# Second attention: hi/lo operands made once by the projection, exponential sums on GpSimd alone, eight-column reciprocals, three small banks

## The chip, the cores and the metric

One Trainium2 chip, one of its cores. The metric is device time in microseconds (us) of one execution of the whole program. In the names below PE is TensorE, PEld its weight loads, DVE VectorE, ACT ScalarE, POOL GpSimd, SP SyncE.

## What is computed

A two-layer decoder over 2,048 tokens plus 16 meta tokens, width 1,024. Layer 0 is a windowed attention and a mixture of experts; layer 1 is a latent attention (MLA) and a mixture of experts. The change is in layer 1's attention. Its projection and its core, cut:

```python
c = h @ w_in
q = (rms_norm(c_q, q_norm) @ w_uq).reshape(B, L, B_HEADS, B_NOPE + B_ROPE)
kv = (rms_norm(c_kv, kv_norm) @ w_ukv).reshape(B, L, B_HEADS, B_NOPE + B_V)
...
s = (jnp.einsum('bqhd,bshd->bhqs', qn, k_nope)
     + jnp.einsum('bqhd,bsd->bhqs', qp, k_pe)).astype(jnp.float32)
s = jnp.where(k_pos[None, :] <= q_pos[:, None], s, NEG_INF)
p = jax.nn.softmax(s, axis=-1).astype(v.dtype)
return jnp.einsum('bhqs,bshd->bqhd', p, v)
```

16 heads, 96 numbers per head in q and k (64 plus 32 rotary, the rotary key shared by all heads), 64 in v, causal over 2,064 keys.

## The kernel before

**Projection, `combine_and_project_b` (L1327 to L1683).** It goes over 17 tiles of 128 rows in a software pipeline of three steps. For each tile PE transposes the normalised rows (L1625), multiplies by `win` (L1632), transposes the latents (L1641), makes the keys (L1649), values (L1659) and queries (L1669), and transposes the queries of the tile before (L1681). ACT and DVE empty PSUM in turns: of the four banks of transposed queries ACT copies two (L1551) and DVE two (L1611), and behind them each copies its half of the next tile's `xT` (L1516, L1577), for which the multiplication by `win` waits. DVE also copies `cT` and the rotary key `kpeT` (L1583, L1586), for which L1649 waits. SP stores `kT` (two transfers, L1435), `kpeT`, `v` and `qT` (L1448) to HBM and loads the rows of two tiles ahead. Rows of the stores of `qT` and `kT` are 512 B long.

**Second attention, `attention_b` (L1686 to L2102).** Heads go in 8 pairs. A pair has 4 groups `g` of 4 query tiles and a group of one tile for the meta rows. The unit of work `U` is one key block against the up to 512 queries of a group: 44 units in groups 0 to 3 and one `early` unit, so 45 per pair and 360 in all. For each unit PE does, in this order: `score(U)` (for each of the two heads three fp32r products hi*hi, hi*lo, lo*hi at L2025 to L2027, and a mask product on the diagonal), the small jobs that the table `work[U]` lists, and `attend(U-2)` (L2084, fp32, two heads side by side in 64 columns each). ACT takes the exponential of both heads in one instruction of 1,024 elements (L1926) into `pT`, a ring of 4.

- Small jobs use two PSUM banks `W` in turns. A `scan` (L2041, 90 per pair, 2 per unit in the steady part) is the plain hi*hi score of one query tile, of which DVE takes the maximum (L1938); the scans run about half a pair ahead and end 22 units before the last unit. A `shift` transposes the maxima (L2053) and DVE writes them negated as row 96 of `q_hi` (L1951, L1955). A `divide` (32 in all, one per group) multiplies the summed exponentials `acc` by a matrix of ones (L2061), DVE inverts all 128x512 results (L1966) and multiplies `O` by them (L1968).
- PE waits for `emptied`, which DVE raises for every small job, before it fills a bank again (`room`).
- The sums of exponentials: POOL adds three of five units (L1880, L1882), DVE two of five for groups 1 to 3 (L1987, L1990), and POOL merges both (L1887).
- Operands: `load(p)` brings `kT` and `qT` of a pair in fp32 into `k_lo`, `q_lo`; ACT rounds them to fp32r (`raise_`, L1908), POOL subtracts in place (`lower`, L1868), in 16 pieces per pair, one pair ahead. For pair 0, SP issues `load(0)`, the four constants, then `load(1)`; PE begins when the last constant has landed.

## Time and profile before

| | |
|---|---|
| median of 3 runs | 4243.5 us (4235.46 to 4255.82) |
| the profiled execution | 4227.94 us, of which the span 4226.2 us |
| PE busy | 3541.5 us, 84% |
| DVE, ACT, POOL busy | 1985.5, 1220.5, 1547.4 us |
| granted clock, mean | 0.916 of full speed |
| projection of layer 1 | 1543 to 1932 us |
| second attention | 1932 to 3200 us |

How to read it: a stage is a stretch of the span, since a barrier stands between stages. Busy PE time is modelled and includes the time in which a product fills the array, so idle time of PE in the waits view is what PE certainly lost, and the spacing of starts is what an instruction costs.

### The profile page before, as it was taken

What the parts mean: (1) busy time and instruction counts of PE and PEld (TensorE: products, weight loads), DVE (VectorE), ACT (ScalarE), POOL (GpSimd) and SP (SyncE); (2) the same over time, 40 slices, a digit from 0 to 9 for tenths busy, and PEclk for the clock granted to TensorE, in tenths of its full rate; (3) what the DMA queues carried; (4) which work ended last, traced back from release to release, by engine and by line L of the source; (5) the groups of instructions that cost most, each with busy time, mean ns of one, the idle gap of its engine ahead of it and who ended that gap; (6) DMA issues with size and microseconds to landing.
All of it is one profiled execution on the core that took longest, in us unless ns stands there. A gap on an engine that the chain in (4) does not pass through costs nothing. (4 is left out here: it accounts for less than half of the span.)

```text
span 4226.2 us, 60080 instructions
## 1 busy us (share of the span) xinstructions
PE 3541.5 (84%) x20251; PEld 2550.4 (60%) x20252; DVE 1985.5 (47%) x4144; ACT 1220.5 (29%) x2335; POOL 1547.4 (37%) x1257
## 2 busy tenths in 40 slices
PE   7999995996999958886999999999996995999920
PEld 5676763775888845554455555555554775888810
DVE  3444444454333325443665666656653553333305
ACT  3444343221222213332232333233222221223201
POOL 2222220222344413333555655655641112444301
PEclk8999997997999979995999999999997997999965
DMA  2100103332988846764011011011003434988618
GB/s 84 33 29 26 33 22 110 120 123 78 357 299 311 304 155 171 200 163 118 8 45 43 8 45 45 6 45 45 6 11 122 129 120 159 348 304 304 215 46 323
DMA packets 370797, 540.13 MB, mean 128 GB/s; under 512 B 94863, under 2 KB 291519, under 8 KB 363312
## 3 DMA queue, kind: packets, MB, share of 16 engines
q1 hardware_dynamic: 343568, 461.28, 35.0%
q0 software_dynamic: 27040, 76.40, 4.7%
q8 instruction: 110, 1.80, 0.2%
q14 instruction: 79, 0.65, 0.0%
HBM read 399.22 MB, written 146.96 MB: 129 GB/s over the span
## 5 line engine op out<-in xcount | busy, mean ns | idle before, releaser
L1882 POOL TENSOR_TENSOR ab_acc<-ab_acc,ab_pT 128x1024 f32<-128x1024 f32 (+4 forms) x208 | 424.7, 2042 | 479.9 <-ACT ab_pT L1926 475.0
L1926 ACT ACTIVATE ab_pT<-ab_S 128x1024 f32<-128x1024 f32 (+2 forms) x360 | 322.4, 895 | 853.1 <-PE ab_S L2027 525.4
L1938 DVE TENSOR_REDUCE ab_mx<-ab_W 128x1 f32<-128x400 f32 (+4 forms) x720 | 377.1, 561 | 370.5 <-PE ab_W L2041 206.6
L2084 PE MATMUL ab_O<-ab_pT,ab_v 128*64 128x512 f32 (+4 forms) x1408 | 349.3, 574 | 0.0
L2025 PE MATMUL ab_S<-ab_q_hi,ab_k_hi 97*128 97x512 f32 (+2 forms) x720 | 317.3, 441 | 0.9 <-DVE ab_q_hi L1955 0.9
L2041 PE MATMUL ab_W<-ab_k_hi,ab_q_hi 96*128 96x400 f32 (+4 forms) x720 | 245.9, 400 | 84.8 <-DMA ab_maskT<-in_mask_bT 29.3
L1026 PE MATMUL pr_PR<-pr_wo_hi,pr_o_hi 128*128 128x512 f32 x544 | 235.1, 432 | 85.3 <-DVE pr_o_lo L896 85.3
L2025 PEld LDWEIGHTS ab_S<-ab_q_hi,ab_k_hi 97*128 97x128 f32 x720 | 141.3, 196 | 266.6 <-ACT ab_pT L1926 133.8
L1300 PE MATMUL ex_G<-ex_xT,ex_wg 128*128 128x160 f32 x2048 | 295.4, 303 | 6.0 <-DMA ex_wu<-in_moe_w_up 5.9
L1300 PEld LDWEIGHTS ex_G<-ex_xT,ex_wg 128*128 128x128 f32 x2048 | 284.6, 193 | 10.4 <-DMA ex_wu<-in_moe_w_up 6.7
L1300 PE MATMUL ex_U<-ex_xT,ex_wu 128*128 128x160 f32 x2048 | 288.6, 299 | 0.0
L1300 PEld LDWEIGHTS ex_U<-ex_xT,ex_wu 128*128 128x128 f32 x2048 | 281.7, 190 | 0.0
L2026 PE MATMUL ab_S<-ab_q_lo,ab_k_hi 96*128 96x512 f32 (+2 forms) x720 | 272.1, 378 | 0.0
L2027 PE MATMUL ab_S<-ab_q_hi,ab_k_lo 96*128 96x512 f32 (+2 forms) x720 | 270.3, 375 | 0.0
L1174 POOL DMA_INDIRECT scratch_y<-ex_y,ex_prow x64 | 64.9, 1013 | 491.3 <-issue 360.1
L1027 PE MATMUL pr_PR<-pr_wo_lo,pr_o_hi 128*128 128x512 f32 x544 | 230.6, 424 | 0.0
L1028 PE MATMUL pr_PR<-pr_wo_hi,pr_o_lo 128*128 128x512 f32 x544 | 229.5, 422 | 0.0
L2041 PEld LDWEIGHTS ab_W<-ab_k_hi,ab_q_hi 96*128 96x128 f32 x720 | 141.5, 203 | 127.8 <-issue 74.4
L1215 DVE TENSOR_TENSOR ex_wd_lo<-ex_wd,ex_wd_hi 128x2048 fp32r<-128x2048 f32 x64 | 146.7, 2292 | 138.3 <-ACT ex_wd_hi L1196 98.4
L1157 POOL DMA_INDIRECT ex_x<-scratch_xn,ex_grow x64 | 171.3, 2677 | 79.0 <-DVEq L1226 60.6
L1026 PEld LDWEIGHTS pr_PR<-pr_wo_hi,pr_o_hi 128*128 128x128 f32 x544 | 113.6, 209 | 113.2 <-issue 82.9
L1990 DVE TENSOR_TENSOR ab_acc<-ab_acc,ab_pT 128x1024 f32<-128x1024 f32 (+3 forms) x88 | 164.0, 1863 | 24.9 <-ACT ab_pT L1926 17.0
(277 smaller groups left out, 7054.6 us busy)
## 6 DMA issues: line engine op xcount, KB each, us to landing
ex_wg<-in_moe_w_gate SPq DMA_DIRECT2D x64, 1024.0 KB
ex_wu<-in_moe_w_up SPq DMA_DIRECT2D x64, 1024.0 KB
ex_wd<-in_moe_w_down SPq DMA_DIRECT2D x64, 1024.0 KB
pr_o<-scratch_oT SPq DMA_DIRECT2D x34, 512.0 KB
scratch_h<-pr_h SPq DMA_DIRECT2D x34, 512.0 KB, 5.0
scratch_xn<-pr_xn SPq DMA_DIRECT2D x34, 512.0 KB
pb_y<-scratch_y SPq DMA_DIRECT2D x17, 1024.0 KB, 8.7
fi_y<-scratch_y SPq DMA_DIRECT2D x16, 1024.0 KB, 9.4
```

The lines of the kernel that those rows point to most:

```text
L1026: nc.tensor.matmul(PR[:, b, :], o_hi[:, c, :], wo_hi[:, c, w], start=(c == 0), stop=False)
L1027: nc.tensor.matmul(PR[:, b, :], o_hi[:, c, :], wo_lo[:, c, w], start=False, stop=False)
L1028: last = nc.tensor.matmul(PR[:, b, :], o_lo[:, c, :], wo_hi[:, c, w], start=False, stop=(c == DC - 1))
L1300: last = nc.tensor.matmul(out[:, f.slot, CAP * k:CAP * k + CAP], w[:, f.slot4, c, P * k:P * k + P], xT[:, f.slot, c, :], start=(c == 0), s ...
L1882: nc.gpsimd.tensor_tensor(to, to, pT[0:r, U % RING, :, 0:n], ALU.add).then_inc(added_pool, 1)
L1926: nc.scalar.activation(pT[0:r, U % RING, :, 0:n], S[0:r, U % 2, :, 0:n], ACT.Exp, scale=B_SCALE).then_inc(exped, 1)
L1938: nc.vector.reduce_max(mx[:, h, t, c:c + 1], W[:, j % 2, 0:n], AX.X).then_inc(emptied, 1)
L2025: nc.tensor.matmul(to, k_hi[:, p % 2, h, kb], q_hi[:, p % 2, h, qs], start=True, stop=False)
L2026: nc.tensor.matmul(to, k_hi[0:QD, p % 2, h, kb], q_lo[:, p % 2, h, qs], start=False, stop=False)
L2027: last = nc.tensor.matmul(to, k_lo[:, p % 2, h, kb], q_hi[0:QD, p % 2, h, qs], start=False, stop=not diagonal)
L2041: last = nc.tensor.matmul(W[:, j % 2, 0:n], q_hi[0:QD, p % 2, h, P * t:P * t + P], k_hi[0:QD, p % 2, h, lo:lo + n], start=True, stop=not d ...
L2084: last = nc.tensor.matmul(O[HD * h:HD * h + HD, G % 2, 512 - n:512], v[0:r, p % 2, h, b, :], pT[0:r, U % RING, h, 0:n], start=(U == opens[ ...
```

## The change

1. The projection makes the rounded part `hi` and the rest `lo` of kT, kpeT and qT: ACT copies each bank rounded (two banks of keys instead of one, four of queries instead of two), and DVE subtracts it from the same bank (two and four). DVE does both parts of the rotary key before it raises `cT_ready`. SP stores both parts.
2. `load(p)` brings both parts straight to `k_hi`, `q_hi`, `k_lo`, `q_lo`; `raise_` and `lower` are gone.
3. POOL adds all units; `acc2`, the adds of DVE and the merge are gone. The ring `pT` has 6 places.
4. `S` is 3 banks of one head each instead of 2 buffers of two heads; an exponential is one head's, 512 elements, 720 instead of 360. `W` has 3 banks. ACT, not DVE, empties the shifts.
5. `divide` becomes `invert` at closes+3 (eight products of one column each: a 128x128 block of `acc` stands, the column of ones moves), a reciprocal of 128x8, `spread` at closes+4 (eight products that spread the reciprocals over 64 columns each), a copy by ACT, and the same multiplication.

Cut to its core (`work`, SP, then POOL, ACT, DVE, PE; the renamed semaphores are left out):

```diff
-                        for a in range(2):
-                            sp.dma_start(dram["kT"].rearrange("(c a) d t -> a d c t", a=2)[a][:, :, columns(j)],
-                                         kT[HD * a:HD * a + HD, j.slot, :, 0:n]).then_inc(k_out[j.slot], 16)
+                        for part, kT in (("hi", kT_hi), ("lo", kT_lo)):
+                            for a in range(2):
+                                sp.dma_start(dram["kT_" + part].rearrange("(c a) d t -> a d c t", a=2)[a][:, :, columns(j)],
+                                             kT[HD * a:HD * a + HD, j.slot, :, 0:n].bitcast(F32)).then_inc(k_out[j.slot], 16)
                         sp.wait_ge(cT_ready, j.count(1, 1))
-                        sp.dma_start(dram["kpeT"][:, columns(j)], kpeT[:, j.slot, 0:n]).then_inc(k_out[j.slot], 16)
+                        sp.dma_start(dram["kpeT_hi"][:, columns(j)], kpe_hi[:, j.slot, 0:n].bitcast(F32)).then_inc(k_out[j.slot], 16)
+                        sp.dma_start(dram["kpeT_lo"][:, columns(j)], kpe_lo[:, j.slot, 0:n].bitcast(F32)).then_inc(k_out[j.slot], 16)
...
-                        sp.wait_ge(qT_act, k.count(2, 2))
-                        sp.wait_ge(qT_dve, k.count(2, 2))
+                        sp.wait_ge(q_low, k.count(4, 4))
                         sp.sem_inc(passed, 1)
-                        sp.dma_start(dram["qT"].rearrange("h d (t q) -> t d h q", q=P)[tile_at(k)].rearrange("a d h q -> (a d) h q"),
-                                     qT[:, k.slot, :, :]).then_inc(q_out[k.slot], 16)
+                        for part, qT in (("hi", qT_hi), ("lo", qT_lo)):
+                            sp.dma_start(dram["qT_" + part].rearrange("h d (t q) -> t d h q", q=P)[tile_at(k)].rearrange("a d h q -> (a d) h q"),
+                                         qT[:, k.slot, :, :].bitcast(F32)).then_inc(q_out[k.slot], 16)
...
-                        for a in (0, 2):
+                        for a in range(4):
                             act.wait_ge(qflipped, k.count(4, a + 1))
                             if a == 0 and k.after(2):
-                                act.wait_ge(q_out[k.slot], k.uses * 16)
-                            nc.scalar.copy(qT[:, k.slot, 4 * a:4 * a + 4, :].rearrange("p c t -> p (c t)"), B[0:QD, 3 + a, :]).then_inc(qT_act, 1)
+                                act.wait_ge(q_out[k.slot], k.uses * 32)
+                            nc.scalar.copy(qT_hi[:, k.slot, 4 * a:4 * a + 4, :].rearrange("p c t -> p (c t)"), B[0:QD, 3 + a, :]).then_inc(q_high, 1)
                 over_steps(act, -1, 2 + NT, 4, NT - 1, step, unroll=4)
...
-                        nc.vector.tensor_copy(kpeT[:, j.slot, :], B[0:ROPE, 3, 3 * P:4 * P])
+                            dve.wait_ge(k_out[j.slot], j.uses * 96)
+                        nc.vector.tensor_copy(kpe_hi[:, j.slot, :], B[0:ROPE, 3, 3 * P:4 * P])
+                        dve.drain()
+                        nc.vector.tensor_tensor(kpe_lo[:, j.slot, :], B[0:ROPE, 3, 3 * P:4 * P], kpe_hi[:, j.slot, :].bitcast(F32), ALU.subtract)
                         dve.drain().then_inc(cT_ready, 1)
-                        dve.wait_ge(kp, j.count(2, 2))
-                        nc.vector.tensor_copy(kT[:, j.slot, 4:8, :].rearrange("p c t -> p (c t)"), B[:, 5, :]).then_inc(k_dve, 1)
+                        for b in range(2):
+                            dve.wait_ge(k_high, j.count(2, 1 + b))
+                            nc.vector.tensor_tensor(kT_lo[:, j.slot, 4 * b:4 * b + 4, :].rearrange("p c t -> p (c t)"), B[:, 4 + b, :],
+                                                    kT_hi[:, j.slot, 4 * b:4 * b + 4, :].rearrange("p c t -> p (c t)").bitcast(F32),
+                                                    ALU.subtract).then_inc(k_low, 1)
...
-                        for a in (1, 3):
-                            dve.wait_ge(qflipped, k.count(4, a + 1))
-                            if a == 1 and k.after(2):
-                                dve.wait_ge(q_out[k.slot], k.uses * 16)
-                            nc.vector.tensor_copy(qT[:, k.slot, 4 * a:4 * a + 4, :].rearrange("p c t -> p (c t)"), B[0:QD, 3 + a, :]).then_inc(qT_dve, 1)
+                        for a in range(4):
+                            dve.wait_ge(q_high, k.count(4, a + 1))
+                            nc.vector.tensor_tensor(qT_lo[:, k.slot, 4 * a:4 * a + 4, :].rearrange("p c t -> p (c t)"), B[0:QD, 3 + a, :],
+                                                    qT_hi[:, k.slot, 4 * a:4 * a + 4, :].rearrange("p c t -> p (c t)").bitcast(F32),
+                                                    ALU.subtract).then_inc(q_low, 1)
...
-    RING = 4
+    RING = 6
+    BANKS = 3
...
-
-    def on_dve(U):
-        p, g, b = units[U]
-        return 0 < g < NG and b > 0 and (U - opens[p, g]) % 5 in (1, 3)
 
...
-                def lower(p, i):
-                    hi, lo = split_piece(p, i)
-                    pool.wait_ge(high, 16 * p + i + 1)
-                    nc.gpsimd.tensor_tensor(lo, lo.bitcast(F32), hi.bitcast(F32), ALU.subtract).then_inc(low, 1)
-                    pool.drain()
...
+                for U, (p, g, b) in enumerate(units):
+                    if g == NG:
+                        continue
                     G, n, r = (NG * p + g) % 2, width(U), depth(U)
-                    pool.wait_ge(exped, U + 1)
                     to = acc[0:r, G, :, 512 - n:512]
+                    pool.wait_ge(exped, 2 * U + 2)
                     if U == opens[p, g]:
                         if NG * p + g >= 2:
                             before = (p, g - 2) if g >= 2 else (p - 1, g + 2)
-                            pool.wait_ge(filled, index[("divide", *before)] + 1)
-                        nc.gpsimd.tensor_copy(to, pT[0:r, U % RING, :, 0:n]).then_inc(added_pool, 1)
+                            pool.wait_ge(filled, index["invert", *before] + 1)
+                        nc.gpsimd.tensor_copy(to, pT[0:r, U % RING, :, 0:n]).then_inc(added, 1)
                     else:
-                        nc.gpsimd.tensor_tensor(to, to, pT[0:r, U % RING, :, 0:n], ALU.add).then_inc(added_pool, 1)
+                        nc.gpsimd.tensor_tensor(to, to, pT[0:r, U % RING, :, 0:n], ALU.add).then_inc(added, 1)
                     pool.drain()
...
-                    if U == closes[p, g]:
-                        if g > 0:
-                            pool.wait_ge(added_dve, dve_adds[U])
-                            nc.gpsimd.tensor_tensor(acc[:, G, :, :], acc[:, G, :, :], acc2[:, G, :, :], ALU.add).then_inc(merged, 1)
-                            pool.drain()
-                        else:
-                            pool.drain().then_inc(merged, 1)
-
...
+                def shift(j, p, g, h):
+                    act.wait_ge(filled, j + 1)
+                    if g == NG:
+                        for k in range(2):
+                            nc.scalar.activation(q_hi[QD:QD + 1, p % 2, k, 0:P], W[QD:QD + 1, j % BANKS, P * k:P * k + P], ACT.Copy, scale=-1.0)
+                    else:
+                        nc.scalar.activation(q_hi[QD:QD + 1, p % 2, h, P * (4 * g + 1):P * (4 * g + 5)], W[QD:QD + 1, j % BANKS, :], ACT.Copy, scale=-1.0)
+                    act.drain().then_inc(emptied_act, 1)
+
+                def spread(j, p, g):
+                    act.wait_ge(filled, j + 1)
+                    if NG * p + g >= 1:
+                        act.wait_ge(o_ready, NG * p + g)
+                    nc.scalar.copy(rb[:, :], W[:, j % BANKS, :]).then_inc(emptied_act, 1)
...
+                        for h in range(2):
+                            act.wait_ge(scored, 2 * U + h + 1)
+                            nc.scalar.activation(pT[0:r, U % RING, h, 0:n], S[0:r, (2 * U + h) % 3, 0:n], ACT.Exp, scale=B_SCALE).then_inc(exped, 1)
+                    for job in work[U]:
+                        kind, *at = job
+                        if kind == "shift":
+                            shift(index[job], *at)
+                        if kind == "spread":
+                            spread(index[job], *at)
...
-                    nc.vector.reduce_max(mx[:, h, t, c:c + 1], W[:, j % 2, 0:n], AX.X).then_inc(emptied, 1)
+                    nc.vector.reduce_max(mx[:, h, t, c:c + 1], W[:, j % BANKS, 0:n], AX.X).then_inc(emptied_dve, 1)
...
-        work[U + 2 if g == NG else U + 4].append(("early" if g == NG else "divide", p, g))
+        if g == NG:
+            work[U + 2].append(("early", p, g))
+        else:
+            work[U + 3].append(("invert", p, g))
+            work[U + 4].append(("spread", p, g))
...
-                    for h in range(2):
-                        sp.dma_start(k_lo[0:HD, b, h, :].bitcast(F32), dram["kT"][2 * p + h]).then_inc(raw_in[b], 16)
-                        if p < 2:
-                            sp.dma_start(k_lo[HD:QD, b, h, :].bitcast(F32), dram["kpeT"]).then_inc(raw_in[b], 16)
-                        sp.dma_start(q_lo[:, b, h, :].bitcast(F32), dram["qT"][2 * p + h]).then_inc(raw_in[b], 16)
+                        sp.wait_ge(scored, 2 * PU * (p - 1))
+                    for to_k, to_q, part, done in ((k_hi, q_hi, "hi", hi_in[b]), (k_lo, q_lo, "lo", lo_in[b])):
+                        for h in range(2):
+                            sp.dma_start(to_k[0:HD, b, h, :].bitcast(F32), dram["kT_" + part][2 * p + h]).then_inc(done, 16)
+                            if p < 2:
+                                sp.dma_start(to_k[HD:QD, b, h, :].bitcast(F32), dram["kpeT_" + part]).then_inc(done, 16)
+                            sp.dma_start(to_q[0:QD, b, h, :].bitcast(F32), dram["qT_" + part][2 * p + h]).then_inc(done, 16)
...
+                def invert(j, p, g):
                     dve.wait_ge(filled, j + 1)
...
+                    nc.vector.reciprocal(rden[:, :, :].rearrange("p h i -> p (h i)"), W[:, j % BANKS, 0:8]).then_inc(inverted, 1)
+                    dve.drain().then_inc(emptied_dve, 1)
...
+                def normalise(j, p, g):
...
-                    nc.vector.reciprocal(den[:, :], W[:, j % 2, :]).then_inc(emptied, 1)
-                    dve.drain()
-                    nc.vector.tensor_tensor(o[:, g % 2, :], O[:, g % 2, :], den[:, :], ALU.mult).then_inc(o_ready, 1)
+                    nc.vector.tensor_tensor(o[:, g % 2, :], O[:, g % 2, :], rb[:, :], ALU.mult).then_inc(o_ready, 1)
...
+                        if 2 * U + h >= 3:
+                            pe.wait_ge(exped, 2 * U + h - 2)
+                        to, qs = S[:, (2 * U + h) % 3, 0:n], slice(at, at + n)
...
-                    G = NG * p + g
-                    pe.wait_ge(merged, G + 1)
+                def invert(j, p, g):
+                    pe.wait_ge(added, adds[closes[p, g]])
                     room(j)
                     for h in range(2):
-                        last = nc.tensor.matmul(W[HD * h:HD * h + HD, j % 2, :], ones[:, :], acc[:, G % 2, h, :], start=True, stop=True)
+                        for i in range(4):
+                            last = nc.tensor.matmul(W[:, j % BANKS, 4 * h + i:4 * h + i + 1], acc[:, g % 2, h, P * i:P * i + P], ones[:, 0:1],
+                                                    start=True, stop=True)
+                    last.then_inc(filled, 1)
+
+                def spread(j, p, g):
+                    pe.wait_ge(inverted, NG * p + g + 1)
+                    room(j)
+                    for i in range(4):
+                        for h in range(2):
+                            last = nc.tensor.matmul(W[HD * h:HD * h + HD, j % BANKS, P * i:P * i + P], rden[:, h, i:i + 1].to_broadcast([P, HD]), ident[:, :],
+                                                    start=True, stop=True)
                     last.then_inc(filled, 1)
```

Where it moves instructions, PE first. The unit with the first quotient (group 0 of pair 0), before (`acc`, `ones`: sums of exponentials and the ones; `O`: attend):

```order
L2041 MATMUL ab_W<-ab_k_hi,ab_q_hi 128x512
L2045 MATMUL ab_W<-ab_mask,ab_identb 128x128
L2041 MATMUL ab_W<-ab_k_hi,ab_q_hi 128x512
L2045 MATMUL ab_W<-ab_mask,ab_identb 128x128
L2041 MATMUL ab_W<-ab_k_hi,ab_q_hi 128x400 x2
L2061 MATMUL ab_W<-ab_acc,ab_ones 64x512 x2
L2084 MATMUL ab_O<-ab_pT,ab_v 64x512 x2
L2025 MATMUL ab_S<-ab_q_hi,ab_k_hi 128x512
```

and of the change (L2003 is a scan, L2023 `invert`, L2032 `spread`, L1987 to L1989 a score, L2056 attend):

```order
L2003 MATMUL ab_W<-ab_k_hi,ab_q_hi 128x512 x2
L2023 MATMUL ab_W<-ab_ones,ab_acc 128x1 x8
L2056 MATMUL ab_O<-ab_pT,ab_v 64x512 x2
...
L2003 MATMUL ab_W<-ab_k_hi,ab_q_hi 128x512
L2007 MATMUL ab_W<-ab_mask,ab_identb 128x128
L2003 MATMUL ab_W<-ab_k_hi,ab_q_hi 128x512
L2007 MATMUL ab_W<-ab_mask,ab_identb 128x128
L2003 MATMUL ab_W<-ab_k_hi,ab_q_hi 128x400 x2
L2032 MATMUL ab_W<-ab_ident,ab_rden 64x128 x8
L2056 MATMUL ab_O<-ab_pT,ab_v 64x512 x2
```

Two products of 64x512 have become eight of 128x1 and, one unit later, eight of 64x128.

DVE in the projection, from the normalised latents of a tile to the next tile's `xT`, before and then of the change:

```order
L1593 COPY pb_v<-pb_B 128x512
L1595 COPY pb_q<-pb_B 128x512
L1600 SCALAR_TENSOR_TENSOR pb_cn<-pb_c,pb_crstd,pb_gq 128x256
L1602 SCALAR_TENSOR_TENSOR pb_cn<-pb_c,pb_crstd,pb_gkv 128x128
L1611 COPY pb_qT<-pb_B 96x512 x2
L98 UNCONDITIONAL_BRANCH
L98 ISA
L1577 COPY pb_xT<-pb_B 128x512
```

```order
L1600 COPY pb_v<-pb_B 128x512
L1602 COPY pb_q<-pb_B 128x512
L1607 SCALAR_TENSOR_TENSOR pb_cn<-pb_c,pb_crstd,pb_gq 128x256
L1609 SCALAR_TENSOR_TENSOR pb_cn<-pb_c,pb_crstd,pb_gkv 128x128
L1616 TENSOR_TENSOR pb_qT_lo<-pb_B,pb_qT_hi 96x512 x4
L98 UNCONDITIONAL_BRANCH
L98 ISA
L1579 COPY pb_xT<-pb_B 128x512
```

Ahead of the copy of `xT` stand four subtractions where two copies stood; on ACT four copies of queries (L1553) stand where two did (L1551).

## Rows read from the trace of the kernel before

**Rows 1.** Windows: stretch, length, busy us of PE, PEld, DVE, ACT, POOL, PEclk, DMA share, GB/s.

```profile
1680.00:1762.00 82.00, 72.68 (x314) 44.29 (x313) 40.59 (x54) 26.48 (x58) 29.79 (x52) 1.00 0.74 198
...
2140.00:3140.00 1000.00, 934.75 (x4370) 525.81 (x4368) 632.95 (x868) 316.60 (x394) 576.26 (x316) 0.97 0.12 31
```

**Rows 2.** Waits of PE, second attention (1962 to 3200 us): total us, times, longest.

```profile
PE ab_W L2041 <- DVE ab_den L1966: 23.6, 29, 1.5
PE ab_W L2041 <- DVEq L1958: 22.5, 53, 0.5
PE ab_W L2061 <- DVE ab_mx L1938: 17.3, 29, 1.3
```

**Rows 3.** Timeline near its end, units without scans: start, us, instruction, idle before.

```profile
3151.55 0.50 PE L2025 MATMUL ab_S<-ab_q_hi,ab_k_hi 97*128 97x512 f32 x1
...
3154.16 0.50 PE L2025 MATMUL ab_S<-ab_q_hi,ab_k_hi 97*128 97x512 f32 x1
...
3160.32 0.69 DVE L1968 TENSOR_TENSOR ab_o<-ab_O,ab_den 128x512 f32<-128x512 f32 x1
...
3163.00 3.12 POOL L1882 TENSOR_TENSOR ab_acc<-ab_acc,ab_pT 128x1024 f32<-128x1024 f32 x1 [0.20 <-ACT ab_pT L1926]
```

**Rows 4.** Timeline, one quotient of the second attention.

```profile
2405.16 1.08 PE L2061 MATMUL ab_W<-ab_acc,ab_ones 128*64 128x512 f32 x4 [0.25 <-DVE ab_mx L1938]
...
2406.04 1.06 PE L2084 MATMUL ab_O<-ab_pT,ab_v 128*64 128x512 f32 x4
...
2406.28 3.36 DVE L1966 RECIPROCAL ab_den<-ab_W 128x512 f32<-128x512 f32 x1 [0.75 <-PE ab_W L2061]
```

**Rows 5.** Timeline of PE, router product and two bf16 products before it.

```profile
1012.76 0.19 PE L1035 MATMUL pr_RK<-pr_both,pr_tri 128*128 128x32 bf16 x1
1012.80 0.18 PE L1036 MATMUL pr_RK<-pr_both,pr_tri 128*128 128x32 bf16 x1
...
1014.62 1.98 PE L1050 MATMUL pr_LG<-pr_wr,pr_xT 128*128 128x36 f32 x16 [0.73 <-ACT pr_xT L878]
```

**Rows 6.** Timeline of PE, first attention, spreading of reciprocals.

```profile
303.77 1.09 PE L598 MATMUL aa_PT<-aa_ident,aa_rden 128*64 128x128 f32 x16 [1.30 <-ACT aa_pT L429]
```

**Rows 7.** Groups by form of POOL, second attention: count, busy us, mean ns, idle before.

```profile
L1882 POOL TENSOR_TENSOR ab_acc<-ab_acc,ab_pT 128x1024 f32<-128x1024 f32 x104 | 247.8, 2382 | 249.7 <-ACT ab_pT L1926 246.1 <-issue 3.6
```

**Rows 8.** Timeline of the projection, the turn from one tile to the next.

```profile
1701.31 0.58 ACT L1551 COPY pb_qT<-pb_B 96x512 f32<-96x512 f32 x1
...
1702.38 1.04 PE L1625 MATMUL pb_B<-pb_ident,pb_xn 128*128 128x128 f32 x8
...
1703.45 0.69 DVE L1577 COPY pb_xT<-pb_B 128x512 f32<-128x512 f32 x1 [0.19 <-PE pb_B L1625]
...
1704.38 5.85 PE L1632 MATMUL pb_B<-pb_win,pb_xT 128*128 128x416 f32 x16 [0.97 <-DVE pb_xT L1577]
...
1711.63 0.27 DVE L1586 COPY pb_kpeT<-pb_B 32x128 f32<-32x128 f32 x1
...
1722.48 1.04 PE L1625 MATMUL pb_B<-pb_ident,pb_xn 128*128 128x128 f32 x8
```

**Rows 9.** DMA of four projection tiles: packets, then issues, KB each, us to landing.

```profile
DMA packets 22330, 16.25 MB, mean 198 GB/s; under 512 B 10423, under 2 KB 20791, under 8 KB 21815
...
scratch_qT<-pb_qT SPq DMA_DIRECT2D x4, 768.0 KB, 5.5
...
scratch_kT<-pb_kT SPq DMA_DIRECT2D x8, 256.0 KB, 3.4
```

**Rows 10.** Timeline of PE, first scan of the second attention.

```profile
1951.36 0.38 PE L2041 MATMUL ab_W<-ab_k_hi,ab_q_hi 96*128 96x16 f32 x1 [29.29 <-DMA ab_maskT<-in_mask_bT]
```

**Rows 11.** DMA issues from 1932 us: count, KB each, us to landing.

```profile
ab_q_lo<-scratch_qT SPq DMA_DIRECT2D x3, 816.0 KB
...
ab_k_lo<-scratch_kT SPq DMA_DIRECT2D x2, 516.0 KB
ab_k_lo<-scratch_kpeT SPq DMA_DIRECT2D x2, 258.0 KB
```

215 lines of the change are left out of this document (77 added, 138 removed).

## The prediction

> **What bounds it now.** I read the windows view first, to see which engine fills the stage. In 1,000 us of the second attention PE is busy 934.75 us, DVE 632.95, ACT 316.60, POOL 576.26, at a granted clock of 0.97 [rows 1]. PE bounds the stage; only its own work and the 65 us in which it stood still count. So I went to PE's waits: it waits on DVE alone, for a free bank of `W`. Behind a whole reciprocal it loses 23.6 us, behind a shift (DVEq) 22.5, and before a quotient, for the last maximum, 17.3 [rows 2]. The smaller waits, not shown, and the first units included, the stage loses 65 us per 1,000 [rows 1], some 80 in its 1,235. The timeline then shows whether an idle PE hides elsewhere: near the end, where there are no scans, a unit starts every 2.61 us (3151.55 to 3154.16), and the reader should see that PE is busy throughout while POOL needs 2.38 us for a full add, and 3.12 when DVE adds beside it [rows 3]. In the projection DMA is busy 0.74 of the time and PE 72.68 of 82 us [rows 1]; a tile takes 20.1 us (two starts of L1625), and PE waits 0.97 us in each for DVE's copy of `xT` [rows 8].
>
> **The change, part by part.**
>
> *Three banks, no long DVE work.* The 3.36 us reciprocal [rows 4], the shifts and the adds leave DVE; it keeps about 0.57 to 0.69 us per scan, two scans a unit. The three waits of [rows 2] lose their cause. I leave 10 us for the first pair, where four scans come per unit. Gain: 80 - 10 = 70 us. More than the 80 it cannot be, since that is all of PE's idle time there.
>
> *The quotient on PE.* Before: from its start at 2405.16 to that of the next product at 2406.04, 0.88 us [rows 4]. After: `invert` is eight fp32 products with 128x128 standing and one column moving. An fp32 product is two rows of the trace (16 for eight). No row has one column. The nearest is the router, 128x128 fp32 standing, 36 columns moving: 16 rows in 1.98 us, the last one's own 0.28 us included, so (1.98 - 0.28)/15 = 0.113 us each and 1.8 us for 16 [rows 5]. The lower bound is the bf16 pair before it, 0.04 us apart (1012.76, 1012.80) [rows 5]: 0.6 us. I take 1.8: the router's standing operand has the same type and size, and 0.113 us is far more than 36 moving columns would account for beside the 0.04 us of the bf16 row with 32. `spread` has an exact twin in the first attention, 16 rows in 1.09 us [rows 6], less 0.15 of the last one's tail: 0.95. Per group 1.8 + 0.95 - 0.88 = +1.87 us, 32 groups: **+60 us** (lower bound 0.6: +21). All of it lies on PE, with nothing to hide it.
>
> The Trainium skill, page "TensorE: Matmul & The Clock Gate", section "LDWEIGHTS (loading the stationary operand)", prices a weight load by its columns, 128/1.2 = 107 ns, against the 113 of the rows. Its section "Back-to-back issue gap" gives some 25 ns for any product of 1 to 64 columns, which as an estimate makes 16 rows cost 0.4 us and the group +0.5 instead of +1.87. The router's rows speak for the first, at 36 columns.
>
> *Sums on POOL alone.* A full add takes 2382 ns [rows 7], the next follows 0.20 us behind an exponential [rows 3], so 2.58 us against PE's 2.61 in units without scans, and against over 3 us with them. Per pair (24 full adds, the narrower ones and the copies) I get about 90 us of POOL in some 150 of PE. A ring of six lets it lag. Cost 0, covered by PE; if PE fell under 2.58 a unit, the last 22 units alone would pay, under 5 us. POOL's 3.12 falls away with DVE's adds.
>
> *Halved exponentials, three banks of S.* The first head's exponential may start before the second is scored; two of 512 elements cost ACT some 1.2 us instead of 1.02 per unit of 2.6. `score` waits for the third product back, done well over 1 us before. The shifts (0.7 us) and the copy of the spread reciprocals go onto ACT, which has 68% idle. What is queued behind them on ACT is the next exponential, which PE needs a unit later: 0.
>
> *No `raise_` and `lower`.* Off ACT and POOL, on no path of PE but the start. 0.
>
> *Start of the attention.* `load(0)` stands ahead of the constants, and PE starts at 1951.36, after 29.29 us idle [rows 10]. The added copy of two heads is 2 x (816 + 516 + 258) KB = 3.18 MB [rows 11]; the load phase moves some 240 GB/s, so **+13 us**. Bound from below: 8, if the rounding that held PE there for parts of a microsecond at a time was worth more; from above 16.
>
> *The projection's engines.* ACT's copies of the queries start at 1701.31 and take 0.58 each [rows 8]; four end at 1703.7. DVE's four subtractions run behind them, 0.69 each as in the multiplication that also reads one operand from PSUM [rows 3], from 1701.95 to 1704.75. The copy of `xT` started at 1703.45 [rows 8] and now starts at 1704.75: +1.3 us, and PE's L1632 waits for it. The rotary key's subtraction (0.27, as its copy L1586 [rows 8]) and a drain, 0.1, stand before `cT_ready`: +0.37. Together +1.7 us a tile, 17 tiles: **+29 us**, range 10 (DVE's row sums, slowed now by POOL, may give back 0.7 and hide the 0.37) to 29.
>
> *The projection's DMA.* A tile has 0.74 x 20.1 = 14.9 us of DMA. It gets 768 + 512 KB more, 2,560 packets of 512 B, plus the rotary key. By bytes, at 198/0.74 = 268 GB/s, that is 5 us; by packets (60.7 us of full work for 22,330) it is 7 [rows 1, 9]. I take 6: 20.9 us, just under the new period of 21.8. It is hidden, with almost no slack; what it costs if the cover is gone is the DMA-bound rival. The last tile's second store, some 3 us, stands before the barrier: **+3**.
>
> **Sum**: -70 + 60 + 13 + 29 + 3 = +35 us. Against the profiled execution's own 4227.94 us that is 4263 us. That execution is 15.6 us under the median of the runs shown; a time for the runs is 4243.5 + 35 = **4278 us**.
>
> **Rivals.**
>
> 1. *DMA bounds the projection.* For it: 0.74 busy before and 6 us more a tile; stores wait for each other in bursts. Against it: the loads run two tiles ahead. At 24 us a tile: 17 x 3.9 = 66 instead of 29, hence 4315. Chance 0.17.
> 2. *One-column products are cheap* (not slower). Decides at rows under some 60 ns. At the lower bound, +21 instead of +60: 4278 - 39 = 4239, no measurable change. By the skill's 25 ns, an estimate, the quotients cost 16 instead of 60: 4234, on the same side. Against it: the router's 113 ns. Chance 0.22 with all cases between -21 and +21, into which a cheap projection (10 instead of 29) and cheap starts also fall.
> 3. *Both: cheap products and a projection that absorbs its additions*, DVE's sums giving back what the subtractions took: -70 + 21 + 8 + 10 + 3 = -28, 4215, faster. Chance 0.11. Nothing in the rows hides 1.3 us before L1632.
> 4. *The banks don't free PE*: the waits move to ACT, which now holds a bank while it finishes an exponential, or to `invert` for POOL. Then 20 to 40 of the 70 us stay: 4298 to 4318, within the slow cases, part of my forecast's upper side.
>
> **How the numbers follow.** A measurement of this kernel tells a change from none beyond about 0.5%, 21 us. The forecast with rival 4 (over +21, under +60) has 0.50, rival 1 0.17, the middle 0.22, rival 3 0.11. Slower by over 0.5%: 0.67; within: 0.22; faster: 0.11. The range leaves out a tenth at either side: from rival 2's 4235 down a little to 4230 (one-column products cheap and a bit of the projection), up to 4325, past rival 1.
>
> **What would show it.** Right: PE's waits on DVE in the attention under 15 us; 16 rows of L2023 in about 2 us at full clock; the first scan some 13 us after where it was, relative to the barrier; starts of L1625 21.8 us apart, the wait before the product by `win` 2.3 us instead of 0.97; DMA share there near 0.95. Wrong: L2023 in under 1.2 us (rival 2); tile periods over 23 us with DMA at 1.0 (rival 1); PE idle over 40 us in the attention with ACT or POOL named (rival 4); a tile period under 21 (rival 3). A change of PE's own spacing in scores would be something I have not seen.

## The result, and the profile after

The changed kernel takes 4264.2 us (median of 13 runs, 4251.42 to 4274.7), the kernel before 4237.33 on the same chip (13 runs, 4221.22 to 4257.19): ratio 1.0059, 95% interval 1.004 to 1.0078. So it is 27 us slower, where 35 were forecast. The profiled executions have spans of 4264.0 and 4226.2 us. I set their difference, +37.8, against the parts:

| part (from the starts and ends in both traces) | before | after | measured | forecast |
|---|---|---|---|---|
| projection, PE's first to last product | 351.5 | 384.0 | +32.5 | +29 |
| last product to first load of the attention | 6.9 | 12.6 | +5.7 | +3 |
| first load to first scan | 22.4 | 35.7 | +13.3 | +13 |
| first scan to first score | 11.5 | 9.3 | -2.2 | 0 |
| first score to last output | 1238.5 | 1238.3 | -0.2 | -10 |
| what lies before and behind (unchanged code) | 2595.2 | 2583.6 | -11.6 | 0 |

The stages that changed cost some 49 us in this pair of executions, where the forecast had 35. The last row is a difference between executions: behind the attention the same code takes 1024.9 us in the trace of the kernel before, and 1011 to 1021 in those of the changed kernel and the eleven versions below that compute the same output. Stage by stage it still looks like a good forecast. But the stages hide a term that I didn't have, and the profile shows it. Windows of the kernel after, in the two stretches of [rows 1] (the columns are the same):

```profile
1680.00:1762.00 82.00, 69.70 (x288) 42.22 (x288) 45.47 (x64) 29.81 (x63) 28.99 (x45) 0.98 0.93 243
2140.00:3140.00 1000.00, 987.73 (x5039) 606.93 (x5038) 344.43 (x704) 359.28 (x677) 556.50 (x286) 0.93 0.20 48
```

In the attention PE stands still 12 us per 1,000 instead of 65, DVE is busy 344 instead of 633, and POOL no more than before. But the granted clock is 0.93, where it was 0.97: PE is busier and slower. PE's waits in the second attention after, which answer to [rows 2] (total us, times, longest):

```profile
PE ab_W L2003 <- DMA ab_maskT<-in_mask_bT: 48.3, 1, 48.3
PE ab_W L2003 <- ACTq L1887: 9.6, 31, 0.4
PE ab_W L2023 <- ACTq L1887: 1.9, 7, 0.3
PE ab_W L2032 <- ACTq L1887: 1.9, 6, 0.5
PE ab_W L2003 <- DVE ab_mx L1922: 1.8, 5, 0.4
```

The waits on DVE have gone as forecast; what is left of the shifts is now ACT's, 0.3 us at a time, and the start's wait is longer. The timeline of PE around a quotient, after (start, us; it answers to [rows 4] and [rows 5]):

```profile
2431.15 0.22 PE L2003 MATMUL ab_W<-ab_k_hi,ab_q_hi 96*128 96x128 f32 x1
...
2431.47 2.55 PE L2023 MATMUL ab_W<-ab_ones,ab_acc 128*128 128x1 f32 x16
2433.95 1.97 PE L2056 MATMUL ab_O<-ab_pT,ab_v 128*64 128x512 f32 x4
2435.85 0.80 PE L1987 MATMUL ab_S<-ab_q_hi,ab_k_hi 97*128 97x512 f32 x1
2436.45 0.63 PE L1988 MATMUL ab_S<-ab_q_lo,ab_k_hi 96*128 96x512 f32 x1
2436.87 0.63 PE L1989 MATMUL ab_S<-ab_q_hi,ab_k_lo 96*128 96x512 f32 x1
2437.30 0.63 PE L1987 MATMUL ab_S<-ab_q_hi,ab_k_hi 97*128 97x512 f32 x1
```

and the windows of the same microseconds (PEclk stands third from the end):

```profile
2431.50:2432.50 1.00, 1.00 (x12) 1.00 (x10) 0.47 (x2) 0.45 (x1) 0.47 (x1) 1.00 0.00 0
2432.50:2439.30 6.80, 6.80 (x22) 4.49 (x22) 0.44 (x3) 1.08 (x2) 1.87 (x1) 0.50 0.00 0
2439.30:2443.00 3.70, 3.16 (x30) 2.14 (x28) 1.15 (x2) 2.18 (x6) 2.35 (x1) 0.99 0.00 0
```

One microsecond into `invert` the granted clock (PEclk) falls to 0.50 (1.2 instead of 2.4 GHz) for 6.8 us, with PE busy in every microsecond before and in it. `attend` then takes 1.97 us instead of 1.06, and the products of a score stand 0.43 us apart instead of 0.24. Behind its first 60 us the attention has 24 such falls and 150 us at half clock; before it had 11 and 68 us. The last of each is the fall at the stage's end, which every version has within 5 us of its last quotient. The other 23 of the changed kernel, and one in its first 60 us, each begin 0.7 to 3.5 us behind the start of an `invert`: 24 of the first 31 `invert`s have such a fall, 7 have none. In the 5 us ahead of it PE had no idle time in 16 of the 24, and 0.4 to 0.6 us in the other eight. The falls of before lie otherwise: those between its first and last quotient begin over 5 us behind one, each with 0.6 to 1.7 us of idle time in the 5 us ahead.

The projection after, one tile (it answers to [rows 8]), and the windows of two falls of the clock there:

```profile
1697.61 0.49 PE L1648 MATMUL pb_B<-pb_ident,pb_cn 128*128 128x128 f32 x3
...
1700.05 2.05 PE L1656 MATMUL pb_B<-pb_cT,pb_wuk 128*128 128x128 f32 x16 [1.84 <-DVEq L1591]
...
1710.55 1.04 PE L1632 MATMUL pb_B<-pb_ident,pb_xn 128*128 128x128 f32 x8
1712.53 0.68 DVE L1579 COPY pb_xT<-pb_B 128x512 f32<-128x512 f32 x1
...
1713.31 0.94 PE L1639 MATMUL pb_B<-pb_win,pb_xT 128*128 128x416 f32 x2 [1.72 <-issue]
```

```profile
1722.60:1726.00 3.40, 3.40 (x11) 2.37 (x10) 1.38 (x2) 1.19 (x3) 0.47 (x2) 0.51 0.87 307
1766.90:1770.30 3.40, 3.40 (x11) 2.37 (x11) 1.38 (x2) 1.19 (x3) 0.50 (x2) 0.50 0.89 288
```

PE waits 1.72 us before the product by `win` instead of 0.97, and 1.84 instead of 1.31 before the keys. Tiles start 21.2 to 21.4 us apart, and 23.0 to 23.1 where such a fall lies in them: five tiles, every second one from 1710 us on. Before it was 20.1, and the steady part had no fall. Two more falls, of 6.8 and 3.4 us, lie in the second and third tile.

### The profile page after: what moved, and what is told of

The parts are those of the page before. It is cut to its first block and busy times, and to the rows that moved or that the text cites. A ratio compares the mean times of both kernels' runs of the same rounds, so it can differ in the third digit from the quotient of the medians.

```text
span 4264.0 us, 62275 instructions
## 1 busy us (share of the span) xinstructions
PE 3617.5 (85%) x21147; PEld 2658.7 (62%) x21148; DVE 1676.9 (39%) x4020; ACT 1295.3 (30%) x2730; POOL 1529.0 (36%) x1217
## 5 line engine op out<-in xcount | busy, mean ns | idle before, releaser
L1875 POOL TENSOR_TENSOR ab_acc<-ab_acc,ab_pT 128x1024 f32<-128x1024 f32 (+2 forms) x320 | 652.4, 2039 | 514.6 <-ACT ab_pT L1907 514.4
L1907 ACT ACTIVATE ab_pT<-ab_S 128x512 f32<-128x512 f32 (+2 forms) x720 | 382.6, 532 | 729.8 <-PE ab_S L1989 447.0
L2056 PE MATMUL ab_O<-ab_pT,ab_v 128*64 128x512 f32 (+4 forms) x1408 | 353.0, 580 | 0.0
L1987 PE MATMUL ab_S<-ab_q_hi,ab_k_hi 97*128 97x512 f32 (+2 forms) x720 | 321.2, 446 | 0.8 <-ACTq L1887 0.8
L1987 PEld LDWEIGHTS ab_S<-ab_q_hi,ab_k_hi 97*128 97x128 f32 x720 | 143.7, 200 | 271.3 <-issue 144.7
L2003 PE MATMUL ab_W<-ab_k_hi,ab_q_hi 96*128 96x400 f32 (+4 forms) x720 | 238.5, 400 | 60.2 <-DMA ab_maskT<-in_mask_bT 48.3
L1989 PE MATMUL ab_S<-ab_q_hi,ab_k_lo 96*128 96x512 f32 (+2 forms) x720 | 274.6, 381 | 0.0
L2003 PEld LDWEIGHTS ab_W<-ab_k_hi,ab_q_hi 96*128 96x128 f32 x720 | 142.3, 206 | 85.6 <-DMA ab_maskT<-in_mask_bT 48.7
L852 POOL DMA_INDIRECT scratch_slot<-pr_rowi,pr_desti x68 | 68.6, 1008 | 272.2 <-DVEq L968 261.8
```

The source lines that it names most:

```text
L1875: nc.gpsimd.tensor_tensor(to, to, pT[0:r, U % RING, :, 0:n], ALU.add).then_inc(added, 1)
L1907: nc.scalar.activation(pT[0:r, U % RING, h, 0:n], S[0:r, (2 * U + h) % 3, 0:n], ACT.Exp, scale=B_SCALE).then_inc(exped, 1)
L1987: nc.tensor.matmul(to, k_hi[:, p % 2, h, kb], q_hi[:, p % 2, h, qs], start=True, stop=False)
L1989: last = nc.tensor.matmul(to, k_lo[:, p % 2, h, kb], q_hi[0:QD, p % 2, h, qs], start=False, stop=not diagonal)
L2003: last = nc.tensor.matmul(W[:, j % BANKS, 0:n], q_hi[0:QD, p % 2, h, P * t:P * t + P], k_hi[0:QD, p % 2, h, lo:lo + n], start=True, stop=n ...
L2056: last = nc.tensor.matmul(O[HD * h:HD * h + HD, G % 2, 512 - n:512], v[0:r, p % 2, h, b, :], pT[0:r, U % RING, h, 0:n], start=(U == opens[ ...
```

## The experiments

Two theories of the attention. **The clock**: `invert` costs its 1.87 us and, besides, the clock that falls behind it. **The price alone**: `invert` and `spread` cost 1.87 us a group, and the falls would come anyway. For the projection: DVE's order, or DMA. All ratios are to the kernel before on the same chip; medians of before were 4240.9 for the quotient as before, the split back, both together and the split alone; 4237.5 for the 64 columns, two banks, DVE's order and the constants first; and 4246.8 for the rest. Where a difference in us is given, it is one of medians, in part from different chips.

### The quotient as before, in the changed kernel

```diff
-            work[U + 3].append(("invert", p, g))
             work[U + 4].append(("spread", p, g))
...
-                    for i in range(4):
-                        for h in range(2):
-                            last = nc.tensor.matmul(W[HD * h:HD * h + HD, j % BANKS, P * i:P * i + P], rden[:, h, i:i + 1].to_broadcast([P, HD]), ident[:, :],
-                                                    start=True, stop=True)
+                    for h in range(2):
+                        last = nc.tensor.matmul(W[HD * h:HD * h + HD, j % BANKS, :], ones[:, :], acc[:, g % 2, h, :], start=True, stop=True)
```

ACT copies the bank to `rb`, and DVE inverts it in four pieces of 128 columns, one behind each maximum.

> The changed kernel with the quotient put back on two wide products (ones standing, the sums moving, as before the change); ACT copies the result out of its bank, DVE inverts it in four pieces of 128 columns between scans; all else as changed. Theory (clock): the one-column products cost their 1.87 us more per group (60 us) and also bring the granted clock down, since 24 of its 24 falls in the attention of the changed kernel come 0.7 to 3.5 us after one; with them gone the attention is at half clock for about 60 us instead of 153 between the first score and the last unit, and the time falls by 60 + 40 to 100 less some 10 of new DVE waits: about 4175 us. Rival (price alone): the clock falls because PE is denser, whatever it does; only the 60 us less 10 come back, about 4214, and the falls stay at 150 us.

Measured: **4158.4 us** (4154.5 to 4163.9), ratio 0.981 (0.978 to 0.9839), 106 less than the changed kernel. The windows view, attention:

```profile
2160.00:3100.00 940.00, 928.08 (x4532) 528.49 (x4531) 440.35 (x811) 378.81 (x713) 587.61 (x303) 1.00 0.21 51
```

The clock is 1.00. From 60 us on there are 37 us at half clock instead of 150, nearly all in one fall in pair 0, behind a wait of PE for maxima. 106 is far over the 50 of the price alone, and more than the 89 that I expected.

### The split back in the attention, and both together

The projection, `load`, `raise_` and `lower` are those of before; POOL's and ACT's pieces stand behind their adds and exponentials.

> The changed kernel with the split put back into the attention (projection, loads, ACT rounding and GpSimd subtraction as before the change); three banks, sums on GpSimd alone and one-column products stay. Theory: the split made by the projection costs 39 us in that stage and 12 at the start of the attention, and hides nothing that PE waits for: about 4264 - 50 = 4214 us, the projection 389 us long, tile period 20.1. Rival: taking raising and lowering off ACT and GpSimd was what let GpSimd add alone; with it back GpSimd has some 115 of 150 us per pair and PE waits for it: 4235 or more, PE idle over 40 us in the attention.

> Both of the above: split in the attention and wide products in the quotient. What is left of the change is three banks, single-head exponentials, sums on GpSimd alone, the reciprocal in pieces. Theory (clock): 4264 - 50 - 90 = about 4125 us. Rival (price alone): about 4165. If GpSimd becomes the bound with lowering back: 4190 or more.

Measured: the first 4251.8 us in the median, ratio 1.0035 (1.0014 to 1.0056), where I expected 4214, and 4227.4 in its profiled run, the fastest; both together **4127.5 us**, ratio 0.9732 (0.9703 to 0.9761). With wide products the split in the projection costs 31 us (4158.4 to 4127.5). With `invert` the median shows only 12. The profiled span is 38 shorter: the projection is 354.7 us long and the gap to the first scan 27.7, together 50 less, and the attention 9 more. The rival's time came (4235 or more), but not its sign: PE idles 25 us in that attention, and 1.6 of them for POOL. Its runs go from 4227 to 4271 us (besides one of 13,651), and the mean granted clock goes with them, from 0.909 down to 0.897; why it differs from run to run stays open. The runs with wide products spread over 9 us.

### Only the split moved, in the kernel before

> The kernel before with only the split moved into the projection (stores and loads of both parts; quotient, two banks, DVE adds as before). Theory: + 39 in the projection, + 12 at the start of the attention, a few us back where GpSimd and DVE no longer contend: 4237 + 45 to 50 = 4285 us. Rival: the attention gains from the freed engines; 4260 or less, and then part of the change's attention gain is the split's.

Measured: 4278.5 us, ratio 1.0101 (1.0068 to 1.0133), +38 to before. Its projection takes 379.0 us (+27.5) and the gap to the first scan is 50.2 (+20.6), as in the changed kernel, with the same five falls in every second tile. But its attention took 18.7 us longer in the profiled run, with 136 us at half clock behind the first 60 where before had 68. That those falls belong to the split and not to this one run isn't shown. The medians say 38.

### Sixty-four columns of ones instead of one

The single edit that tells the clock from the price: the same 16 rows, the same standing blocks, the same waits.

```diff
-                            last = nc.tensor.matmul(W[:, j % BANKS, 4 * h + i:4 * h + i + 1], acc[:, g % 2, h, P * i:P * i + P], ones[:, 0:1],
+                            last = nc.tensor.matmul(W[:, j % BANKS, 64 * (4 * h + i):64 * (4 * h + i) + 64], acc[:, g % 2, h, P * i:P * i + P], ones[:, 0:64],
```

> The changed kernel, in which each of the 256 products of `invert` moves 64 columns of ones instead of one (the bank W is filled with 8 x 64 columns, the reciprocal takes every 64th). 16 rows stay 16 rows with the same 128x128 standing operand, and I expect them about 0.113 us apart as before, 1.8 us in all, since the standing operand sets the spacing. In the trace of the changed kernel all 24 falls of the granted clock in the attention come 0.7 to 3.5 us behind an invert. Theory A (it is the emptiness of the one-column products, TensorE's array nearly idle for 1.8 us, that the granted clock answers with a fall): most of the falls go, the time at half clock behind the first 60 us of the attention drops from 150 us to under 60, and the run comes out near 4264 - 45 = 4220. Theory B (any row of weight loads one behind the other does it, whatever moves): 20 or more falls stay and the time stays at 4260 to 4266. If the rows came 0.2 us apart instead, the time would rise by 45.

Measured: **4207.7 us** (4198.8 to 4220.6), ratio 0.9936 (0.9911 to 0.9961): 56.5 less, and faster than before. Its windows, and PE's timeline at a quotient:

```profile
2160.00:3140.00 980.00, 966.76 (x5252) 589.62 (x5251) 353.92 (x721) 374.51 (x705) 579.87 (x300) 1.00 0.20 49
```

```profile
2470.13 0.70 PE L2003 MATMUL ab_W<-ab_k_hi,ab_q_hi 96*128 96x512 f32 x2
2470.67 1.90 PE L2023 MATMUL ab_W<-ab_ones,ab_acc 128*128 128x64 f32 x16
2472.50 0.44 PE L2043 MATMUL ab_W<-ab_pT,ab_v 16*64 16x128 f32 x4
```

The 16 rows take 1.83 us to the next product (108 to 113 ns each), against 106 to 111 ns with one column where the clock holds. PE's work is in no way less. From the end of the start's half clock (27 us) to the last quotient not one fall is left. PE's idle time hasn't changed (2.0 us a pair of heads against 1.8), and `spread` is the same. So the one-column products bring the clock down, not the weight loads, and moving 63 columns that nobody reads saves 56 us. The other traces agree: in the four further versions with one-column products (the split back, DVE's order, no stores of lo, the constants first) 22 to 24 of the first 31 `invert`s each have a fall that begins 0.5 to 3.6 us behind their start, and in the other version with 64 columns none has.

### Two banks instead of three

In the version with both parts undone, `BANKS = 2`.

> The version with the split in the attention, the sums on GpSimd, and two wide products for each quotient whose reciprocal goes in four pieces of 128 columns between maxima (4127.5 us), with two banks W for the small jobs instead of three; nothing is left out. It tells whether the third bank or the absence of long DVE instructions freed PE. If the short DVE work does it (a maximum of 0.6 us and a piece of 0.85 us stand behind each scan, two scans per unit of 2.9 us): PE's waits before scans rise by under 15 us, 4130 to 4145. If the bank does it: with two banks a scan waits for the maximum of the last scan but one, behind which a piece of the reciprocal may stand, and for ACT when a shift holds a bank: 40 to 70 us more, 4165 to 4200.

Measured: 4208.3 us, ratio 0.9935 (0.9911 to 0.9959): 81 more in the median, 63 in the profiled spans. I expected 40 to 70 if the bank does it, under 15 if short DVE work does; the median lies above both. PE's waits there (total, times, longest):

```profile
PE ab_W L2038 <- ACTq L1912: 26.2, 51, 1.6
PE ab_W L2057 <- DVE ab_mx L1951: 10.9, 22, 0.7
PE ab_W L2067 <- DVE ab_mx L1951: 4.5, 7, 0.6
PE ab_W L2050 <- ACTq L1912: 4.2, 7, 0.6
```

It is the bank: with two, 22 quotients wait for a maximum, the scans behind a shift or a copy of ACT wait longer, and five falls of 6.8 us come with it. PE's idle time in the attention grows by 30 us (29 to 60).

### The projection: DVE's order

Two of the four subtractions stand behind the multiply-adds on `h` (L1565), ahead of the wait for `rstd`.

```diff
                     dve.drain().then_inc(summed, 1)
+                    if m.live():
+                        late(m)
                     dve.wait_ge(rstd_ready, i.count(1, 1))
...
-                        for a in range(4):
+                        for a in range(2):
```

> The changed kernel, in which two of DVE's four subtractions of queries in the projection stand behind the copy of xT and the two multiply-adds on h (L1565), where DVE waited 2.35 us for the row's rstd; nothing is left out. If DVE's order sets the tile period (my prediction's step): the copy of xT starts when ACT's does, the wait of PE before the product by win falls from 1.7 to under 0.8 us, the period from 21.3 to about 20.3, and the 3.4 us falls of the clock in every second tile, which came with that longer wait, go too (1.7 us for each of 8): 4264 - 17 - 14 = 4233, or 4247 without the falls. If DMA sets it (share 0.93 at 21.4 us a tile, so 19.9 us of full work): the period can't go under 19.9, and as the stores of the queries now start 3.5 us later in the tile, SP's loads behind them start later: then 4258 to 4275.

Measured: 4245.65 us, ratio 1.0029 (1.0005 to 1.0053), 18.6 less. The timeline of a tile:

```profile
1703.50 0.61 ACT L1517 COPY pb_xT<-pb_B 128x512 f32<-128x512 f32 x1
...
1703.70 0.69 DVE L1591 COPY pb_xT<-pb_B 128x512 f32<-128x512 f32 x1 [0.21 <-PE pb_B L1643]
...
1704.49 5.83 PE L1650 MATMUL pb_B<-pb_win,pb_xT 128*128 128x416 f32 x16 [0.83 <-ACT pb_xT L1517]
...
1712.66 2.05 PE L1667 MATMUL pb_B<-pb_cT,pb_wuk 128*128 128x128 f32 x16 [1.91 <-DVEq L1605]
```

Both halves of `xT` are copied at once, the wait is 0.83 us and names ACT, and tiles start 20.5 to 20.7 us apart. Of the seven falls two of 3.4 us are left. (The expectation has eight in the steady part; there were five.) The projection takes 361.4 us instead of 384.0, at a DMA share of 0.95: DVE's order it was.

### The projection: no stores of lo

> The changed kernel without SP's stores of the lo parts of kT and qT in the projection; DVE still makes them. The attention loads the hi parts a second time in their place, and the exponential is scaled by a further 1e-6, so that all of them are near 1: the output isn't the attention's. The projection then has its old DMA load (768 + 256 KB in place of twice that per tile) and its new engine work. If the engines set the tile period: starts of the product by win stay 21.3 us apart with 23.1 in every second, at a DMA share near 0.72, and only the end of the stage gains, since one store of 768 KB instead of two stands before the barrier (12.6 us from the last product to the first load back to about 7): 4264 - 6 = 4258. If the DMA sets it: periods of 20.1 to 20.6, 17 x 1 us and more, 4240 or less. The attention's instructions are the same; its time may differ only if the clock answers to the data.

Of this kernel only the stages up to and including the attention can be read. The last mixture of experts routes tokens by values that are others here; the program executed more instructions (66,419 in all instead of 62,275) and took 331 us longer behind the attention, so the total of 4594.8 says nothing. The attention runs the same instructions on other values and comes out alike: 1234.4 us with 147 at half clock behind the first 60, against 1238.3 and 150. The projection's windows:

```profile
1680.00:1762.00 82.00, 67.92 (x291) 41.96 (x290) 44.98 (x67) 30.08 (x66) 28.95 (x51) 0.98 0.68 181
```

With DMA at 0.68 instead of 0.93, tiles still start 21.2 to 21.5 us apart, 23.0 with a fall. DMA didn't bound the stage. From the last product to the first scan it takes 43.1 us instead of 48.7: the second store of the last tile costs 5.6.

### The constants first

SP issues the four constants ahead of `load(0)`.

> The changed kernel, in which SP issues the four constants of the second attention ahead of the loads of pair 0, not behind them; nothing is left out. The first scan now waits 48.3 us in the profile, for the last constant, which lands 35 us after the first load is issued, behind 3.2 MB of hi, 3.2 MB of lo and 1.1 MB of v. My prediction's step (the bytes ahead of the constants at some 240 GB/s) says that the constants (0.16 MB) land within 2 to 3 us, the scan then waits for hi alone, some 14 us after the first issue, and the first score for lo, some 28 us after it, instead of 44.5: 15 us less, 4249. Rival (the constants' landing is late by itself, whatever stands ahead): the first scan starts within 3 us of where it was, 4262 to 4266.

Measured: 4254.7 us, ratio 1.005 (1.0031 to 1.007), 9.5 less. PE's waits:

```profile
PE ab_W L2003 <- DMA ab_q_hi<-scratch_qT_hi: 31.2, 1, 31.2
...
PE ab_S L1987 <- DMA ab_q_lo<-scratch_qT_lo: 5.4, 1, 5.4
```

The scan starts 15.7 us earlier, 19.4 us behind the first issue (I had 14 from 240 GB/s), then the first score waits 5.4 us for `lo`: 11 us of the 15 come through.

### Together

> The changed kernel with three edits together: 64 columns of ones instead of one in each product of invert (measured -56.5), two of the four subtractions of queries behind the multiply-adds on h (-18.6), the constants ahead of the loads (-9.5). They lie in stages of their own, so they should add up: 4264.2 - 84.6 = 4180. If an earlier start of the attention or of the projection's end only moved the falls of the clock, or the loads collided, less: 4190 to 4200.

> The changed kernel with the quotient of two wide products and a reciprocal in four pieces (4158.4), and the edits of the projection (-18.6) and of the constants (-9.5): 4130 if they add up. It keeps the split in the projection and stands against the version with the split in the attention, 4127.5: the split in the projection would then cost no more than the 3 us that lie between.

> The version with the split in the attention and wide products (4127.5), with the constants issued ahead of the loads of pair 0. There the first scan waits for the six loads of k and q (3.2 MB) and the first rounding by ACT anyway; only the 1.1 MB of v, some 5 us at 230 GB/s, stand between them and the constants. So I expect 4 to 5 us less, 4123, and not the 9.5 of the version with hi and lo loads. Rival: the landing of the constants doesn't depend on what stands ahead, 4127.

Measured: 4178.3 us (ratio 0.9833, 0.9817 to 0.9849) against 4180 expected; 4131.9 (0.9723, 0.9707 to 0.9738) against 4130; 4132.0 (0.9718, 0.9697 to 0.9739) against 4123. The first two add up as they should. The third is a miss: its interval lies on that of the version without the edit. Without the edit k and q have landed 17.2 us behind the first issue, the first roundings end 2.4 us later, and the constants are there 1.7 us behind that. So there was little to gain, and the issues of the constants, 1.8 us of SP ahead of the loads, took it: the first scan starts 21.9 us behind SP's first issue, and 21.3 without the edit.

The three versions near 4130 can't be told apart. Each beats both kernels: what they share is three banks, single-head exponentials with three banks of scores, sums on POOL alone, and a quotient of wide products whose reciprocal is cut into pieces. Of these only the third bank `W` was taken away by itself. The version with two banks is 29 us faster than before, and which of the others brings that no run tells; nor whether a whole reciprocal would cost PE anything beside three banks.

## Why the prediction was right, and where not

**The quotient, +60: right, and incomplete.** One pair of heads in the steady part, from its fourth quotient (pair 3) to that of the next pair, in the trace:

| kernel | us per pair | at half clock | PE idle |
|---|---|---|---|
| before | 149.5 | 4.8 | 9.3 |
| after | 153.7 | 20.5 | 1.8 |
| 64 columns of ones | 144.9 | 0 | 2.0 |
| quotient as before | 137.5 | 0 | 1.8 |
| split in the attention, too | 138.5 | 0 | 2.8 |
| the same with two banks | 146.3 | 4.8 | 6.8 |

From "quotient as before" to "64 columns" it is 7.4 us for four groups, 1.85 each; the step said 1.87 from the router's row. At full clock `invert` takes 1.77 to 1.85 us to the next product (the step had 1.8) and `spread` mostly 0.89 to 0.93 (0.95). The page "TensorE: Matmul & The Clock Gate" of the Trainium skill, section "LDWEIGHTS (loading the stationary operand)", has one column in 1/1.2 ns, as an estimate 107 ns for such a load; the rows stand 111 to 113 ns apart at full clock (106 to 111 in the mean, since the first gap is shorter), close to it, and 213 to 216 at half clock, twice that. The 25 ns of its section "Back-to-back issue gap", on which rival 2 had an estimate, only one gap comes near: in every second `invert` the second row starts 28 to 31 ns behind the first. From "64 columns" to the changed kernel it is 8.8 us more for 20.5 us at half clock, 0.43 us lost for each. This is the term that I hadn't: about +63 us over the attention (1175.4 to 1238.3), the half-clock time of before (68 us, some 29 us lost) going off against it. I had argued the price of the rows from the router and never asked what 1.8 us of one-column products do to the clock.

**The bubbles, -70: right for the idle time that is shown, too small for what it brought.** PE's shown idle time in the attention fell from 85.4 to 17.4 us, by 68. But before, at full clock, a pair would take 149.5 - 0.43 x 4.8 = 147.4, and with the old quotient and no bubbles it takes 137.5: 9.9 us a pair, 1.0 of it for the split that has left (138.5). For the other 8.9 PE's shown idle time fell by 6.5. So 2.4 us a pair, some 19 in all, were bubbles that stood in no wait: short ones, inside the modelled end of the product before. The spacing of starts shows them. With the same two products side by side, at full clock and with the shown idle time left off, a scan of 400 columns started 272 ns behind the last row of a shift before, and 110 in the version with the old quotient and the split in the attention (138.5); a scan of 512 columns started 167 ns behind a mask product, against 40. Over the pair all such differences make 2.3 us. "More than the 80 it cannot be, since that is all of PE's idle time" was wrong, since that is all of PE's *shown* idle time. Two banks show the same: 7.8 us longer a pair, 4.0 of it idle and 2.1 the clock. Pair 0 and the end, 200.7 us before, took 184.3: pair 0's idle time fell by 10.4 us (14.3 to 3.9), though I had left 10 there.

So the attention's sum, in this pair, is -9.9 + 7.4 + 8.8 - 2.1 (the falls of before) = +4.2. From the fourth quotient to the last, seven pairs, it is +16.2 (1037.8 to 1054.0), since the time at half clock differs from pair to pair in both traces; pair 0 and the end give that back. The forecast of -10 against -0.2 came near because two errors went against each other: the clock that I had left out and the bubbles that I had held too small. That is luck.

**The projection, +29 against +32.5: right in sum, wrong in make.** The step took 1.3 us before the product by `win` and 0.37 before the keys. The waits grew by 0.75 and 0.53; all of PE's idle time in the stage by 18.9 us. The five falls in every second tile cost 1.7 us each, some 8.6, again a term that I hadn't. Together that is the +27.5 of the version with only the split moved. The other 5 us lie in the first three tiles, with the two falls there; that version has neither, and the version with the split back in the attention has the longer one too, so they are not shown to come from the change. The step had DVE's copy of `xT` 1.3 us late; it starts 1.98 us behind the transposes instead of 1.07 [rows 8], 0.9 late, since the four subtractions (2.48 us) follow ACT's copies more closely than I had it. That DMA would be hidden (0.93, forecast 0.95) was right, and rival 1 falls with the stores left out.

**The start and the last stores, +13 and +3:** 13.3, and 5.7. The stores of `qT_lo` go out right behind those of `qT_hi` and land 8.4 us behind their issue (the last one 9.5), where one store took the 5.5 of [rows 9].

**Rivals.** Rival 2 and 3 needed rows under some 60 ns: they stand 111 to 113 apart. Rival 4: ACT is named now, with 13 us in all, not 20 to 40. POOL's add takes 2368 ns and holds up no product. The last step, the time of the runs, came out 14 us high (4278 against 4264): the runs show +27, the profiled pair +37.8, in which the -11.6 of unchanged code is no gain of the change.

## What to carry to other kernels

Sixteen rows with one moving column each cost as much here as sixteen with 64, since each has a standing operand of its own to load (1.77 to 1.85 us against 1.82 to 1.90), and behind 24 of the first 31 times with one column TensorE's clock fell. If such a row of loads can't be avoided, move columns that nobody reads; better here was to keep the wide product and cut the reciprocal into pieces between the short work of VectorE. Read the granted clock beside PE's busy time: a change that fills PE's gaps can look perfect in the waits and give much of it back in the clock. Taking the third PSUM bank for small jobs away cost 63 us in the profiled spans, where PE's shown idle time grew by 30, so take shown idle time as the least, not the most, that bubbles cost.

## What the runs showed of the hardware

- The granted clock can fall with hardly any idle time of PE in the records (none in the 5 us before in 16 of 24 falls, at most 0.6 us in the rest): behind 24 of the first 31 times sixteen rows of 128x1, and behind none of 31 times sixteen rows of 128x64, at nearly the same spacing of the rows. The Trainium skill, page "TensorE: Matmul & The Clock Gate", section "Terms", says that the chip gates this clock by how busy PE is; here the record of PE's busy time didn't show the difference between the two, only the clock did.
- A microsecond at half clock cost 0.43 us of progress in this stage, where the same section of the Trainium skill puts the loss at half the time spent there. The products of scores go from 0.24 to 0.43 us apart, and the rows of `invert` from 0.11 to 0.21.
- Four versions whose steady part is (nearly) free of falls repeat well: 9, 9, 8 and 8 us between the fastest and the slowest of 5 runs, against 23 us of the changed kernel and 36 of the one before (13 runs each, and more runs spread further). With 64 columns it was 22 in 10 runs, though, and 18 in 5 for the split back in the attention with the constants first, so the falls aren't all of it.
